# The last token block of the out- and down-projections computed one column half after the other, with three instead of two blocks' affine parts on GpSimd in the last normalisation

## The chip, the cores and the metric

The kernel runs on one core of a Trainium2 chip. The metric is the device time of one execution in microseconds (us); the median of 3 runs before the change is 1435.14 us (1434.94 to 1436.96).

The engines are TensorE (PE in the profile, PEld its weight loads), VectorE (DVE), ScalarE (ACT), GpSimd (POOL), and SyncE (SP), which issues all DMAs of this kernel. Each runs its own instructions in order and waits for the others by semaphores.

## What is computed

A trunk of two layers on 512 tokens with 1024 features: a token mixer (gated DeltaNet in layer 0, differential attention in layer 1) and a gated convolutional FFN in each layer, every one followed by a residual sum and a LayerNorm. Cut to what the change touches:

```python
def layer_norm(x, g, b):
    mu = jnp.mean(xf, -1, keepdims=True)
    var = jnp.mean(jnp.square(xf - mu), -1, keepdims=True)
    return ((xf - mu) * lax.rsqrt(var + LN_EPS)) * g + b

for i in range(DEPTH):
    m = gated_deltanet(x, ...) if i == 0 else diff_attention(x, ...)   # ends with  o @ w_out
    x = layer_norm(DEEPNORM_ALPHA * x + m, ln_mix_g[i], ln_mix_b[i])
    f = conv_ffn(x, w_up, conv_w, conv_b, w_down)                      # ends with  (silu(a) * b) @ w_down
    x = layer_norm(DEEPNORM_ALPHA * x + f, ln_ffn_g[i], ln_ffn_b[i])
```

## The kernel before

**Tiling.** The 512 tokens are four blocks of 128 (`tb` 0 to 3; `NT` is 4). A projection back to the model width (the two mixers' `w_out`, the two FFNs' `w_down`) makes 128 x 1024 sums for each block, in two PSUM banks: column half 0 and half 1, 512 columns each. The contraction runs over chunks `k` of 128: 8 in a mixer, 22 in a down-projection. Every product is computed as three matmuls, since weights and activations are each split into a high and a low part. One `unit` (lines 1592 to 1606) is one chunk for one block: three matmuls of 512 columns for each half, six in all.

**Weights.** A chunk of 512 KB is loaded by SP into one of two `raw` slots. ACT copies it into `w_hi` (L356, and L860 in `split_up`), DVE subtracts that to get `w_lo` (L361), and this frees the `raw` slot for SP's next load. `w_hi` and `w_lo` have four slots, so a chunk may only be split when the chunk that was in its slot has been used by all four token blocks. PE says so with the semaphore `chunk_done`, counted up by the last matmul of a chunk's half 1 in the last token block. After a mixer, ACT's `split_up(l, r)` for the first four chunks of `w_up` (r = 0 to 3) waits until `w_out`'s chunk r has been counted.

**Around the end of a mixer** (`mixer_rest` and `ffn_start` on PE, `mixer_out` on ACT and on DVE) each engine follows a written order. PE: the rest of block 2; the 8 units of block 3, with the transposes (`turn_out`, L1579) of the normalised block 0 after 18 matmuls of it and of block 1 after 30; then the first 256 tokens of three `w_up` tiles, the transposes of block 2, the first 256 tokens of the fourth tile, the transposes of block 3, and the other 256 tokens of the four tiles. ACT: deviations of blocks 0 and 1, `split_up` 0 and 1, the copies of the transposed blocks 0 and 1 to `x_hi` (L623), `split_up` 2, deviation of block 2, `split_up` 3, deviation of block 3, the copies of blocks 2 and 3. DVE: `stats` and `scaled` of blocks 0 and 1, `split` of the first chunk, `lo` of block 0 (`x_lo`, L1026), `split` of the second chunk, `lo` of block 1, `stats` of block 2, a `split`, `stats` of block 3, a `split`, `scaled` of blocks 2 and 3, `lo` of blocks 2 and 3.

**The normalisation** on DVE: `stats` is the residual sum of each half out of PSUM (L1297), the statistics of each half (L1301), and their aggregate (L1303). ACT takes the root (L831). `scaled` is either done by DVE alone (L1312 subtracts the mean and multiplies by `g`, L1314 is the reciprocal, L1321 multiplies by it and adds `b`, one half at a time), or, for blocks below `POOL_TB`, DVE only normalises (L1314, then L1317) and GpSimd multiplies by `g` and adds `b` (L588, L590). `POOL_TB = [0, 2, 0, 2]`: the two mixers' normalisations have none on GpSimd, the FFNs' have blocks 0 and 1.

**The end.** Blocks are finished in order; SP stores each (`tb` 0 and 1 after GpSimd, `tb` 2 as a whole after DVE, `tb` 3 in two halves) and then waits for all stores.

Of the kernel before, what the change touches and what calls it, by code (L numbers as in the profile page):

```python
# [40 lines left out]
NT = T // P  # L41
D = 1024
KT = D // P
HEADS = 8
# [3 lines left out]
JT = FFN // P  # L48
# [24 lines left out]
HELD = WS  # L73
# [1 line left out]
             [(0, 1), (2, 3), (4, 5), (6, 7)]]  # L75
TURN_BANKS = [OUT_BANKS[1], OUT_BANKS[0], OUT_BANKS[1], OUT_BANKS[2]]
UP_BANKS = [(0, 1, 2, 3), (0, 1, 4, 5)]
POOL_TB = [0, 2, 0, 2]


C_GDN_IN = 0
# [2 lines left out]
C_DOWN = [C_UP[0] + 2 * JT, 0]  # L84
# [14 lines left out]
BOTH = (0, 1)  # L99
# [45 lines left out]
def build(nc, a):  # L145
    ctx = ExitStack()
    with ctx:
# [15 lines left out]
        u_hi = sb("u_hi", [P, JT, T], F32R)  # L163
        u_lo = sb("u_lo", [P, JT, T], F32R)
# [34 lines left out]
        bn = sb("bn", [P, NT, 2, 6])  # L199
        mv = sb("mv", [P, NT, 2])  # L200
# [190 lines left out]
        def _(sp):  # L391
# [97 lines left out]
            load_up(1)  # L489
            load_gb(3)  # L490
            load_down(1)
            for tb in range(NT):
                rows_out = a["out"][0, tb * P:(tb + 1) * P, :]
                if tb < POOL_TB[3]:
                    sp.wait_ge(ln_pool, LP[3, "b", tb])
                    sp.dma_start(rows_out, x_tok[:, tb, :]).then_inc(stored, 16)
                elif tb < NT - 1:
                    sp.wait_ge(ln_dve, LN[3, "y", tb, 1])
                    sp.dma_start(rows_out, x_tok[:, tb, :]).then_inc(stored, 16)
                else:  # L500
                    for half in range(2):
                        c = slice(half * T, (half + 1) * T)
                        sp.wait_ge(ln_dve, LN[3, "y", tb, half])
                        sp.dma_start(rows_out[:, c], x_tok[:, tb, c]).then_inc(stored, 16)
# [4 lines left out]
        def _(pool):  # L509
# [72 lines left out]
            def affine(i):  # L582
                for tb in range(POOL_TB[i]):
                    y = x_tok[:, tb, :]
# [426 lines left out]
        def _(dve):  # L1011
# [36 lines left out]
            a_in, z = ab[:, 0, :, 0:HEADS], ab[:, 1, :, 0:HEADS]  # L1048
# [239 lines left out]
            def stats(i, tb):  # L1288

                def own(*key):  # L1290
                    dve.wait_ge(ln_dve, LN[i, *key])

                for half in range(2):
                    wait_done(dve, ST_OUT[i], tb, half)
                    z = x_tok[:, tb, half * T:(half + 1) * T]
                    psum = bank[OUT_BANKS[i][tb][half]][:, :]
                    nc.vector.scalar_tensor_tensor(z, z, ALPHA, psum, ALU.mult,  # L1297
                                                   ALU.add).then_inc(ln_dve, 1)
                for half in range(2):
                    own("z", tb, half)  # L1300
                    nc.vector.bn_stats(bn[:, tb, half, :], x_tok[:, tb, half * T:(half + 1) * T]).then_inc(ln_dve, 1)  # L1301
                own("bn", tb, 1)
                nc.vector.bn_aggr(mv[:, tb, :], bn[:, tb, :, :].rearrange("p a b -> p (a b)")).then_inc(ln_dve, 1)  # L1303
                own("mv", tb)

            def scaled(i, tb):

                y, mean, rstd = x_tok[:, tb, :], mv[:, tb, 0:1], std[:, tb:tb + 1]
                if tb >= POOL_TB[i]:
                    if tb == POOL_TB[i]:  # L1310
                        dve.wait_ge(gb_loaded, 32 * (i + 1))
# [261 lines left out]
        def _(pe):  # L1573
# [21 lines left out]
            def unit(i, tb, k, c, K, hi, lo, held, done, which=BOTH):  # L1595

                pe.wait_ge(lo_ready, c + 1)
                tok, (high, low) = slice(tb * P, (tb + 1) * P), chunk_at(c)
                for half in which:
                    out, cols = bank[OUT_BANKS[i][tb][half]][:, :], slice(half * T, (half + 1) * T)  # L1600
                    nc.tensor.matmul(out, hi[:, k, tok], high[:, cols], start=(k == 0), stop=False)  # L1601
                    nc.tensor.matmul(out, hi[:, k, tok], low[:, cols], start=False, stop=False)  # L1602
                    ins = nc.tensor.matmul(out, lo[:, k, tok], high[:, cols], start=False, stop=(k == K - 1))  # L1603
                    if held and half == 1:
                        ins.then_inc(chunk_done, 1)
                    elif done:
                        ins.then_inc(tb_done, 1)
# [28 lines left out]
            def mixer_unit(l, tb, k, which=BOTH):  # L1636
                unit(2 * l, tb, k, (C_GDN_OUT, C_ATT_OUT)[l] + k, HEADS, u_hi, u_lo, tb == NT - 1, k == HEADS - 1, which)
# [203 lines left out]
            def turn_out(i, tb):  # L1841

                if tb < POOL_TB[i]:
                    pe.wait_ge(ln_pool, LP[i, "b", tb])
                else:
                    pe.wait_ge(ln_dve, LN[i, "y", tb, 1])
                turn(i + 1, tb)
# [19 lines left out]
                    for r in range(4, 8):  # L1867
                        tile(C_UP[l], it, T_UP[l] // 2 + 2 * it + r // 2, r, r)

            def down_unit(l, tb, k, last_block=NT - 1):  # L1870
                unit(2 * l + 1, tb, k, C_DOWN[l] + k, JT, u_hi, u_lo, tb == last_block, k == JT - 1)

            def down(l):

                pe.wait_ge(f_dve, 1 + 4 * (JT * l + 1))
                for tb in (1, 2, 3):
                    down_unit(l, tb, 0, 0)
                pe.wait_ge(bank_read[0], T_UP[l] // 2 + JT + 1)
                pe.wait_ge(bank_read[1], T_UP[l] // 2 + JT + 1)
                down_unit(l, 0, 0, 0)  # L1880
                for k in range(1, JT - HELD):
                    pe.wait_ge(f_dve, 1 + 4 * (JT * l + k + 1))
                    for tb in range(NT):
                        down_unit(l, tb, k)
                for tb in range(NT):
                    for k in range(JT - HELD, JT):
                        if tb == 0:
                            pe.wait_ge(f_dve, 1 + 4 * (JT * l + k + 1))
                        if l == 0 and tb == NT - 1 and k == JT - HELD + 2:
                            turn_out(1, 0)  # L1890
                        down_unit(l, tb, k)

            def mixer_rest(l):

                for k in range(HELD + 1 - l, HEADS):
                    mixer_unit(l, 2, k)
                for k in range(HEADS):
                    if k in (3, 5):
                        turn_out(2 * l, k // 4)
                    mixer_unit(l, NT - 1, k)  # L1900

            mixer_unit(0, 1, HEADS - 2, (1,))
            for k in range(3):
# [7 lines left out]
            ffn_start(0)  # L1911
            ffn(0)
            down(0)


# [196 lines left out]


def norm_steps(i):
    stats = [[("z", tb, 0), ("z", tb, 1), ("bn", tb, 0), ("bn", tb, 1), ("mv", tb)] for tb in range(NT)]
    affine = [[("inv", tb), ("n", tb)] if tb < POOL_TB[i] else [("c", tb), ("inv", tb), ("y", tb, 0), ("y", tb, 1)]
              for tb in range(NT)]
    if i % 2 == 0:
        parts = [stats[0], stats[1], affine[0], affine[1], stats[2], stats[3], affine[2], affine[3]]
    else:  # L2120
        parts = [p for tb in range(NT) for p in (stats[tb], affine[tb])]
    return [(i, *key) for part in parts for key in part]
# [29 lines left out]
```

## Time and profile before

| | |
|---|---|
| median of 3 runs | 1435.14 us |
| span of the profiled execution (first to last instruction) | 1435.2 us |
| PE busy | 1399.5 us, 98% |
| DVE / ACT / POOL busy | 868.1 / 649.7 / 80.0 us |
| chain that ended last | PE 89%, DVE 7%, ACT 2% |
| first mixer's end | 404 to 438 us |
| first down-projection's end | 773 to 806 us |
| second mixer's end | 1042 to 1077 us |
| second down-projection's end, and the program's | 1405 to 1435 us |

The profile page gives the span as the profiled execution's time; the span agrees with the median to 0.1 us. Busy time is the time an instruction occupies its engine; an idle time in brackets behind a row is the wait just ahead of that instruction, with what ended it. Matmul rows overlap, so the distance between two starts tells how fast PE goes.

### The profile page before, as it was taken

The numbers are of one execution on the slowest core, as the hardware profiler recorded it, in microseconds if no ns is written. First come the engines' busy times: TensorE is split into PE (matmuls) and PEld (weight loads), VectorE is DVE, ScalarE is ACT, GpSimd is POOL, SyncE is SP. The second block draws the span as 40 slices with busy tenths as digits, with TensorE's granted clock in tenths as the row PEclk, the third lists the DMA queues.
The fourth block names the chain that finished last, engine by engine and source line by source line (L and its number), as shares of the span: only waits on it lengthen the run. The fifth ranks groups of instructions, "written<-read, shape, count | busy, mean of one in ns | idle before, by whom it ended". The sixth has DMA issues, their size and how long they took to land.

```text
span 1435.2 us, 20166 instructions
## 1 busy us (share of the span) xinstructions
PE 1399.5 (98%) x7042; PEld 1141.9 (80%) x7042; DVE 868.1 (60%) x1361; ACT 649.7 (45%) x1042; POOL 80.0 (6%) x92
## 2 busy tenths in 40 slices
PE   8999999999999999999999999999999999999997
PEld 7788788888788888888888776667688888888886
DVE  4766677666676666666424527777586666665226
ACT  4666566676334444444212235665424444443211
POOL 3000000000000000000002011111000000000002
PEclk9999999999999999999999999999999999999999
DMA  6212211121212333334322222121222333334231
GB/s 190 70 52 67 66 44 38 52 64 60 74 46 67 97 100 102 88 102 145 115 90 86 74 73 60 44 73 58 74 74 74 103 88 102 99 107 134 99 103 58
DMA packets 157726, 118.84 MB, mean 83 GB/s; under 512 B 5898, under 2 KB 145644, under 8 KB 157676
## 3 DMA queue, kind: packets, MB, share of 16 engines
q1 hardware_dynamic: 157676, 118.17, 27.4%
q8 instruction: 32, 0.52, 0.2%
q14 instruction: 18, 0.15, 0.0%
HBM read 116.04 MB, written 2.11 MB: 82 GB/s over the span
## 4 chain that ended last, share of the span: by engine, by line
PE 89%; DVE 7%; ACT 2%; issue 1%; DMA 1%; SPq 0%; DVEq 0%; ACTq 0%
PE bank L1613 16%; PE bank L1615 16%; PE bank L1614 15%; PE bank L1601 8%; PE bank L1603 8%; PE bank L1602 8%; PE bank L1672 4%; PE bank L1679 2%; PE bank L1987 1%; PE bank L1670 1%; PE bank L2005 1%; PE bank L1948 1%; PE bank L1579 1%; DVE w_lo L361 1%; DVE Tc L1137 1%
## 5 line engine op out<-in xcount | busy, mean ns | idle before, releaser
L1613 PE MATMUL bank<-x_hi,w_hi 128*128 128x512 f32 (+1 forms) x1160 | 459.7, 396 | 3.1 <-DVE x_lo L1026 2.0
L1615 PE MATMUL bank<-x_hi,w_lo 128*128 128x512 f32 (+1 forms) x1160 | 438.1, 378 | 0.0
L1614 PE MATMUL bank<-x_lo,w_hi 128*128 128x512 f32 (+1 forms) x1160 | 437.3, 377 | 0.0
L361 DVE TENSOR_TENSOR w_lo<-raw,w_hi 128x1024 fp32r<-128x1024 f32 x194 | 238.0, 1229 | 243.6 <-ACT w_hi L356 238.2
L356 ACT ACTIVATE w_hi<-raw 128x1024 fp32r<-128x1024 f32 x186 | 195.0, 1051 | 167.7 <-PE bank L1603 139.1
L1613 PEld LDWEIGHTS bank<-x_hi,w_hi 128*128 128x128 f32 x1160 | 219.4, 189 | 41.3 <-issue 4.1
L1615 PEld LDWEIGHTS bank<-x_hi,w_lo 128*128 128x128 f32 x1160 | 218.5, 188 | 41.2
L1614 PEld LDWEIGHTS bank<-x_lo,w_hi 128*128 128x128 f32 x1160 | 219.4, 189 | 35.9 <-issue 2.9
L1601 PE MATMUL bank<-w_hi,u_hi 128*128 128x512 f32 x416 | 164.7, 396 | 3.0 <-DVE w_lo L361 3.0
L1603 PE MATMUL bank<-w_hi,u_lo 128*128 128x512 f32 x416 | 162.5, 391 | 0.0
L1602 PE MATMUL bank<-w_lo,u_hi 128*128 128x512 f32 x416 | 162.4, 390 | 0.0
L1601 PEld LDWEIGHTS bank<-w_hi,u_hi 128*128 128x128 f32 x416 | 78.4, 188 | 19.3 <-DVE w_lo L361 3.2
L1603 PEld LDWEIGHTS bank<-w_hi,u_lo 128*128 128x128 f32 x416 | 78.4, 188 | 16.4
L1602 PEld LDWEIGHTS bank<-w_lo,u_hi 128*128 128x128 f32 x416 | 78.4, 189 | 16.3 <-issue 0.5
L909 ACT ACTIVATE u_hi<-acc_b 128x512 f32 (+1 forms) x44 | 27.8, 632 | 116.9 <-DVE acc_b L1438 116.9
L1082 DVE SCALAR_TENSOR_TENSOR scr<-bank,vec,scr 128x511 f32<-128x511 f32 (+2 forms) x72 | 53.7, 746 | 32.4 <-ACT scr L674 28.5
L906 ACT ACTIVATE acc_a<-acc_a 128x512 f32<-128x512 f32 x44 | 27.8, 632 | 78.8 <-DVE acc_a L1433 78.8
L588 POOL TENSOR_TENSOR x_tok<-x_tok,gb 128x1024 f32<-128x1024 f32 x4 | 9.6, 2389 | 818.2 <-DVE x_tok L1317 818.2
L902 ACT ACTIVATE acc_b<-bank,vec 128x512 f32<-128x512 f32 x44 | 34.2, 777 | 45.9 <-PE bank L1615 45.9
L1430 DVE SCALAR_TENSOR_TENSOR acc_b<-bank,vec,acc_b 128x511 f32<-128x511 f32 x44 | 33.0, 749 | 36.1 <-ACT acc_b L902 36.1
L1441 DVE TENSOR_TENSOR u_lo<-acc_b,u_hi 128x512 f32 (+1 forms) x44 | 30.5, 693 | 39.9 <-ACT u_hi L909 39.9
L902 ACT ACTIVATE acc_a<-bank,vec 128x512 f32<-128x512 f32 x44 | 34.2, 777 | 22.4 <-PE bank L1615 22.4
(292 smaller groups left out, 1791.5 us busy)
## 6 DMA issues: line engine op xcount, KB each, us to landing
raw<-in_ffn_w_up SPq DMA_DIRECT2D x88, 512.0 KB, 3.8
raw<-in_ffn_w_down SPq DMA_DIRECT2D x44, 512.0 KB, 3.2
raw<-in_gdn_w_in SPq DMA_DIRECT2D x32, 512.0 KB, 4.1
raw<-in_diff_w_in SPq DMA_DIRECT2D x24, 512.0 KB, 3.7
raw<-in_gdn_w_out SPq DMA_DIRECT2D x8, 512.0 KB, 3.2
raw<-in_diff_w_out SPq DMA_DIRECT2D x8, 512.0 KB, 3.3
x_tok<-in_x SPq DMA_DIRECT2D x4, 512.0 KB, 5.9
ROW<-decay_rows SPq DMA_DIRECT2D x8, 256.0 KB, 3.1
```

The source lines that it names most:

```text
L356: nc.scalar.activation(w_hi[:, s, :], raw[:, (base + r) % RAW, :], ACT.Copy).then_inc(hi_ready, 1)
L361: nc.vector.tensor_tensor(w_lo[:, s, :], raw[:, (base + r) % RAW, :], w_hi[:, s, :].bitcast(F32), ALU.subtract).then_inc(lo_ready, 1)
L902: nc.scalar.activation(acc, b[:, :], ACT.Identity, bias=fcb(l, t), scale=fcw(l, 2, t)).then_inc(f_act, 1)
L1082: ins = nc.vector.scalar_tensor_tensor(acc[:, sh:T], bank[r % 2][:, 0:T - sh], gcw(3 - sh, i * 8 + h), acc[:, sh:T], ALU.mult, ALU.add)
L1430: nc.vector.scalar_tensor_tensor(acc[:, 1:T], b[:, 0:T - 1], fcw(l, 1, t), acc[:, 1:T], ALU.mult, ALU.add).then_inc(f_dve, 1)
L1601: nc.tensor.matmul(out, hi[:, k, tok], high[:, cols], start=(k == 0), stop=False)
L1602: nc.tensor.matmul(out, hi[:, k, tok], low[:, cols], start=False, stop=False)
L1603: ins = nc.tensor.matmul(out, lo[:, k, tok], high[:, cols], start=False, stop=(k == K - 1))
L1613: nc.tensor.matmul(out, hi, x_hi[:, k, cols], start=(k == 0), stop=False)
L1614: nc.tensor.matmul(out, hi, x_lo[:, k, cols], start=False, stop=False)
L1615: ins = nc.tensor.matmul(out, lo, x_hi[:, k, cols], start=False, stop=last)
L1672: ins = nc.tensor.matmul(out, lhsT(n), rhs(n), start=True, stop=True)
```

## The change

Three edits.

1. PE's order in the last block (`tb` 3): in both mixers and for the last four chunks of both down-projections, all chunks for half 0 come first, then all chunks for half 1. The number of matmuls stays, and the transposes that stand inside the block stay behind as many matmuls of it as before: 18 and 30 in a mixer, 12 in the first down-projection.
2. DVE's `stats` for block 3: sum and statistics of half 0, then sum and statistics of half 1, in place of both sums and then both statistics.
3. `POOL_TB[3]` from 2 to 3: in the last normalisation GpSimd takes the affine part of block 2 too. SP stores blocks in the order 0, 1, 3, 2.

```diff
-POOL_TB = [0, 2, 0, 2]
+POOL_TB = [0, 2, 0, 3]
...
-            for tb in range(NT):
+            for tb in (0, 1, 3, 2):
                 rows_out = a["out"][0, tb * P:(tb + 1) * P, :]
...
+                if tb == NT - 1:
+                    for half in BOTH:
+                        summed(half)
+                        measured(half)
+                else:
+                    for half in BOTH:
+                        summed(half)
+                    for half in BOTH:
+                        measured(half)
...
-                for tb in range(NT):
+                for tb in range(NT - 1):
                     for k in range(JT - HELD, JT):
                         if tb == 0:
                             pe.wait_ge(f_dve, 1 + 4 * (JT * l + k + 1))
-                        if l == 0 and tb == NT - 1 and k == JT - HELD + 2:
-                            turn_out(1, 0)
                         down_unit(l, tb, k)
+                for half in BOTH:
+                    if l == 0 and half == 1:
+                        turn_out(1, 0)
+                    for k in range(JT - HELD, JT):
+                        down_unit(l, NT - 1, k, NT - 1, (half,))
...
-                for k in range(HEADS):
-                    if k in (3, 5):
-                        turn_out(2 * l, k // 4)
-                    mixer_unit(l, NT - 1, k)
+                for half in BOTH:
+                    for k in range(HEADS):
+                        if (half, k) in ((0, 6), (1, 2)):
+                            turn_out(2 * l, half)
+                        mixer_unit(l, NT - 1, k, (half,))
```

PE at the first mixer's last block (bank5 is its half 0, bank7 its half 1; `w_hi`, `w_lo` are chunks 0 to 3 in turn). Before, the first chunk:

```order
L1601 MATMUL bank5<-w_hi,u_hi 128x512 [waits lo_ready]
L1602 MATMUL bank5<-w_lo,u_hi 128x512
L1603 MATMUL bank5<-w_hi,u_lo 128x512
L1601 MATMUL bank7<-w_hi,u_hi 128x512
L1602 MATMUL bank7<-w_lo,u_hi 128x512
L1603 MATMUL bank7<-w_hi,u_lo 128x512
```

This is the first chunk, both halves; the next chunk follows in the same way. PE at the same place after the change, from the end of half 0 (chunks 6 and 7) into half 1 (chunk 0):

```order
L1612 MATMUL bank5<-gdn_hi2_124,u_hi 128x512 [waits lo_ready]
L1613 MATMUL bank5<-gdn_lo2_128,u_hi 128x512
L1614 MATMUL bank5<-gdn_hi2_124,u_lo 128x512
L1612 MATMUL bank5<-gdn_hi3_125,u_hi 128x512 [waits lo_ready]
L1613 MATMUL bank5<-gdn_lo3_129,u_hi 128x512
L1614 MATMUL bank5<-gdn_hi3_125,u_lo 128x512
L1612 MATMUL bank7<-w_hi,u_hi 128x512 [waits lo_ready]
L1613 MATMUL bank7<-w_lo,u_hi 128x512
L1614 MATMUL bank7<-w_hi,u_lo 128x512
```

Chunk 0 is complete, and counted in `chunk_done`, after the 6th matmul of the block before, and after the 27th now.

DVE at the program's end, where `x_tok` is the residual stream and bn, mv, std are the statistics. Before, from block 2's aggregate to block 3's:

```order
L1303 BN_AGGR mv<-bn 128x2 [waits ln_dve]
L1312 SCALAR_TENSOR_TENSOR x_tok<-x_tok,mv,gb 128x1024 [waits gb_loaded,ln_dve]
L1314 RECIPROCAL std<-std 128x1 [waits ln_act]
L1321 SCALAR_TENSOR_TENSOR x_tok<-x_tok,std,gb 128x512 [waits ln_dve]
L1321 SCALAR_TENSOR_TENSOR x_tok<-x_tok,std,gb 128x512
L1297 SCALAR_TENSOR_TENSOR x_tok<-x_tok,bank 128x512 [waits tb_done]
L1297 SCALAR_TENSOR_TENSOR x_tok<-x_tok,bank 128x512 [waits chunk_done]
L1301 BN_STATS bn<-x_tok 128x6 [waits ln_dve] x2
```

and after the change, from the same aggregate to block 3's subtraction (here L1323):

```order
L1314 BN_AGGR mv<-bn 128x2 [waits ln_dve]
L1325 RECIPROCAL std<-std 128x1 [waits ln_act,ln_dve]
L1328 TENSOR_SCALAR x_tok<-x_tok,mv,std 128x1024 [waits ln_dve]
L1297 SCALAR_TENSOR_TENSOR x_tok<-x_tok,bank 128x512 [waits tb_done]
L1302 BN_STATS bn<-x_tok 128x6 [waits ln_dve]
L1297 SCALAR_TENSOR_TENSOR x_tok<-x_tok,bank 128x512 [waits chunk_done]
L1302 BN_STATS bn<-x_tok 128x6 [waits ln_dve]
L1314 BN_AGGR mv<-bn 128x2 [waits ln_dve]
L1323 SCALAR_TENSOR_TENSOR x_tok<-x_tok,mv,gb 128x1024 [waits gb_loaded,ln_dve]
```

Block 2's three large operations became one, and block 3's first statistics moved ahead of its second sum. On GpSimd a third pair of L588 and L590 stands at the end.

## Rows read from the trace of the kernel before

**Rows 1.** The page, the chain of work that ended last, by engine.

```profile
PE 89%; DVE 7%; ACT 2%; issue 1%; DMA 1%; SPq 0%; DVEq 0%; ACTq 0%
```

**Rows 2.** Timeline, ACT, first mixer's end: start us, us, operation [idle before <-releaser].

```profile
412.63 1.06 ACT L860 ACTIVATE w_hi<-raw 128x1024 fp32r<-128x1024 f32 x1 [1.64 <-PE bank L1603]
...
419.35 1.08 ACT L623 ACTIVATE x_hi<-bank 128x512 fp32r<-128x512 f32 x2 [2.53 <-PE bank L1579]
422.54 1.06 ACT L860 ACTIVATE w_hi<-raw 128x1024 fp32r<-128x1024 f32 x1 [2.10 <-DMA raw<-in_ffn_w_up]
```

**Rows 3.** Timeline, DVE, the same stretch.

```profile
416.14 1.22 DVE L361 TENSOR_TENSOR w_lo<-raw,w_hi 128x1024 fp32r<-128x1024 f32 x1
417.28 1.28 DVE L1026 TENSOR_TENSOR x_lo<-bank,x_hi 128x512 fp32r<-128x512 f32 x2
...
419.98 1.29 DVE L1026 TENSOR_TENSOR x_lo<-bank,x_hi 128x512 fp32r<-128x512 f32 x2 [0.28 <-ACT x_hi L623]
421.18 1.28 DVE L1297 SCALAR_TENSOR_TENSOR x_tok<-x_tok,bank 128x512 f32<-128x512 f32 x2
...
428.97 1.28 DVE L1312 SCALAR_TENSOR_TENSOR x_tok<-x_tok,mv,gb 128x1024 f32<-128x1024 f32 x1
...
430.36 1.41 DVE L1321 SCALAR_TENSOR_TENSOR x_tok<-x_tok,std,gb 128x512 f32<-128x512 f32 x2
```

**Rows 4.** Timeline, PE, the same stretch; L1579 are the transposes of one block.

```profile
412.15 0.39 PE L1603 MATMUL bank<-w_hi,u_lo 128*128 128x512 f32 x1
...
417.80 0.39 PE L1603 MATMUL bank<-gdn_hi,u_lo 128*128 128x512 f32 x1
...
432.35 1.04 PE L1579 MATMUL bank<-ident,x_tok 128*128 128x128 f32 x8
...
438.10 0.38 PE L1613 MATMUL bank<-x_hi,w_hi 128*128 128x256 f32 x1 [0.97 <-DVE x_lo L1026]
```

**Rows 5.** Timeline, second mixer's end: ACT's first split and DVE's end of block 2.

```profile
1051.58 1.06 ACT L860 ACTIVATE w_hi<-raw 128x1024 fp32r<-128x1024 f32 x1 [3.00 <-PE bank L1603]
...
1069.32 1.41 DVE L1321 SCALAR_TENSOR_TENSOR x_tok<-x_tok,std,gb 128x512 f32<-128x512 f32 x2
```

**Rows 6.** Timeline, PE, two of its longest waits.

```profile
794.25 0.50 PE L1601 MATMUL bank<-v_hi,x_hi 128*128 128x512 f32 x1 [1.89 <-DVE x_lo L1026]
...
1013.74 0.79 PE L1601 MATMUL bank<-w_hi,u_hi 128*128 128x512 f32 x1 [3.02 <-DVE w_lo L361]
```

**Rows 7.** Windows: stretch, us, busy us of each engine, granted clock of PE, DMA.

```profile
793.00:799.00 6.00, 4.75 (x15) 3.76 (x16) 5.97 (x9) 0.55 (x1) 0.00 (x0) 0.72 0.40 126
...
1012.00:1017.00 5.00, 3.26 (x10) 2.40 (x12) 2.82 (x4) 0.40 (x2) 0.00 (x0) 0.66 0.48 144
...
436.00:442.00 6.00, 5.03 (x43) 4.79 (x42) 1.29 (x2) 1.81 (x3) 0.00 (x0) 1.00 0.01 3
```

**Rows 8.** Timeline, the program's end, by engine: PE, GpSimd, DVE, SP.

```profile
1426.43 0.39 PE L1603 MATMUL bank<-w_hi,u_lo 128*128 128x512 f32 x1
...
1422.23 2.40 POOL L590 TENSOR_TENSOR x_tok<-x_tok,gb 128x1024 f32<-128x1024 f32 x1
...
1423.58 2.14 DVE L1312 SCALAR_TENSOR_TENSOR x_tok<-x_tok,mv,gb 128x1024 f32<-128x1024 f32 x1
...
1427.16 1.28 DVE L1297 SCALAR_TENSOR_TENSOR x_tok<-x_tok,bank 128x512 f32<-128x512 f32 x2
...
1429.91 1.28 DVE L1312 SCALAR_TENSOR_TENSOR x_tok<-x_tok,mv,gb 128x1024 f32<-128x1024 f32 x1
...
1432.08 0.99 SPq L504 DMA_DIRECT2D out_x<-x_tok  x2
```

**Rows 9.** One line's instructions, L1317: duration ns min/median/max, first and last start.

```profile
L1317 DVE TENSOR_SCALAR x_tok<-x_tok,mv,std x4: 811/881/2284, 777.7 to 1418.7; 128x1024 f32<-128x1024 f32 x4
```

**Rows 10.** DMA of the last 18 us: issues by line, KB each, median us to landing.

```profile
out_x<-x_tok SPq DMA_DIRECT2D x3, 512.0 KB, 2.7
out_x<-x_tok SPq DMA_DIRECT2D x2, 256.0 KB, 2.1
```

More of the change, by code:

```diff
@@ L1291, in own, with summed @@
                     dve.wait_ge(ln_dve, LN[i, *key])
-                for half in range(2):
+                def summed(half):
                     wait_done(dve, ST_OUT[i], tb, half)
@@ L1298, in stats, with measured @@
                                                    ALU.add).then_inc(ln_dve, 1)
-                for half in range(2):
+                def measured(half):
                     own("z", tb, half)
                     nc.vector.bn_stats(bn[:, tb, half, :], x_tok[:, tb, half * T:(half + 1) * T]).then_inc(ln_dve, 1)
+                if tb == NT - 1:
[7 more added lines that the diff above has]
+                        measured(half)
                 own("bn", tb, 1)
@@ L1868, in ffn, with down_unit @@
                         tile(C_UP[l], it, T_UP[l] // 2 + 2 * it + r // 2, r, r)
-            def down_unit(l, tb, k, last_block=NT - 1):
-                unit(2 * l + 1, tb, k, C_DOWN[l] + k, JT, u_hi, u_lo, tb == last_block, k == JT - 1)
+            def down_unit(l, tb, k, last_block=NT - 1, which=BOTH):
+                unit(2 * l + 1, tb, k, C_DOWN[l] + k, JT, u_hi, u_lo, tb == last_block, k == JT - 1, which)
             def down(l):
@@ L2114, in norm_steps @@
 def norm_steps(i):
-    stats = [[("z", tb, 0), ("z", tb, 1), ("bn", tb, 0), ("bn", tb, 1), ("mv", tb)] for tb in range(NT)]
+    stats = [[("z", tb, 0), ("z", tb, 1), ("bn", tb, 0), ("bn", tb, 1), ("mv", tb)] for tb in range(NT - 1)]
+    stats.append([(name, NT - 1, half) for half in BOTH for name in ("z", "bn")] + [("mv", NT - 1)])
     affine = [[("inv", tb), ("n", tb)] if tb < POOL_TB[i] else [("c", tb), ("inv", tb), ("y", tb, 0), ("y", tb, 1)]
```

## The prediction, made before the changed kernel ran

> **What bounds the kernel now.** I read the page first. The chain of work that ended last is PE for 89% [rows 1], so time is lost only where PE waits, or in the tail after its last matmul. Then I read the timelines of the four places that the change touches, engine by engine, and asked at each who is late.
>
> At the end of a mixer PE does not wait for the last block's normalisation at all. DVE ends block 2 at 430.36 + 1.41 = 431.77 [rows 3], and PE comes to that block's transposes at 432.35 [rows 4]: 0.58 us of slack. The only wait near is 0.97 us behind the last transposes [rows 4]. DVE itself stands in an unbroken row of work from 416.14 on [rows 3]; what it has to do is fixed by its order, not by when the sums arrive.
>
> At the program's end DVE is the bound. PE's last matmul starts at 1426.43, DVE sums block 3 from 1427.16 and subtracts its mean at 1429.91, and SP issues the last stores from 1432.08 [rows 8].
>
> **The change part by part.**
>
> *PE's order in the last block of a mixer.* The matmuls are the same, and the transposes stay behind the same number of them, so PE itself gains and loses nothing. But the order moves the moment at which chunks are counted as used. Before, `w_out`'s chunk 0 is done with the 6th matmul of the block, which starts at 412.15 [rows 4]; ACT's first `split_up` starts at 412.63 [rows 2], 0.48 us later, so that count is what it waits for. Now chunk 0 is done with the 27th matmul. The slots do not move, and the 27th starts at 417.80 [rows 4]; ACT's split then starts at 418.28 and ends, at 1.06 us each [rows 2], at 419.34. That is 5.65 us later than before.
>
> Queued behind it on ACT are the second split (its chunk is counted 0.7 us after the first, inside the first split's time) and the copies of the transposed blocks 0 and 1. They begin at about 418.28 + 2 x 1.0 = 420.3 in place of 415.7 and 419.35 [rows 2]. DVE, in its own order, comes to the subtraction of that split at 416.14 [rows 3] and must now wait until 419.38: 3.24 us. From there: subtraction until 420.5; `x_lo` of block 0 cannot start until 0.63 us after ACT's copy begins (419.98 against 419.35, [rows 2, 3]), so at 420.9; 1.20 for it, 1.14 for the next split, 1.20 for `x_lo` of block 1 (the pitches of [rows 3]): the statistics of block 2 start at 424.45 in place of 421.18, 3.27 us late. The wait of 0.28 before the second `x_lo` [rows 3] disappears and pays for most of the new 0.4.
>
> *The order of DVE's statistics in block 3.* A pair of sums or statistics takes 1.28 us, less than twice one, since the second starts while the first drains [rows 3]. Statistics that wait for the sum just ahead of them lose about 0.1 us each: 0.2 us, between 0 and 0.3. It lies inside DVE's row, ahead of the end of block 2. That end was 421.18 to 431.77, 10.59 us, and comes at 424.45 + 10.59 + 0.2 = 435.24. What the halves were to gain here, an earlier sum, is worth nothing: DVE reaches block 3 at about 428, four us after its last matmul.
>
> PE comes to the transposes of block 2 at 432.35, or up to 0.3 us later because its first `w_up` tile has to wait a little for `x_lo` of block 1. It now waits until 435.3: **3.0 us** lost, in a wait of about 2.6 us. A second cover is thin: the third `w_up` chunk is loaded only after DVE's first subtraction, and landed at 422.54 [rows 2]; 3.24 us later it is split at 426.9, and DVE wants it at 427.2. If that load takes 0.3 us longer than before, the excess is added.
>
> *PE's clock.* After the wait of 1.89 us the granted clock was 0.72 on average over six us (it sat at 1.2 GHz for most of it), a loss of 0.28 x 6 = 1.7 us; after 3.02 us it was 0.66 over five, again 1.7; after 0.97 us it stayed at 1.00, 2.4 GHz [rows 4, 6, 7]. The new wait of 2.6 us lies between two that were followed by a fall. I take 1.6 us, since part of the slow time may fall into the wait itself; the bounds are 0 and 1.7.
>
> Each mixer thus loses 3.0 + 1.6 = 4.6 us. The second repeats the first: its first split (1051.58) and its end of block 2 (1069.32) stand 38.95 and 38.96 us behind the first's [rows 2, 3, 5]. Two mixers: **9.2 us**.
>
> *The first down-projection.* Block 2 is summed before the new order begins, the transposes stay behind 12 matmuls of block 3, and the wait of 1.89 us there ends with `x_lo` of block 1 [rows 6], which stands ahead of block 3's statistics on DVE. I take nothing; the 0.2 us of the statistics is the upper bound.
>
> *The end.* DVE loses block 2's three large operations, of which the first alone took 2.14 us in place of 1.28 [rows 8], and gets one tensor_scalar of 0.81 us [rows 9]. It starts near 1424.2 and ends near 1425.2 (1425.0 to 1425.4). Block 3's first sum and statistics fit in front of PE's last release, which with the 0.48 of above is 1426.9. From sum to subtraction took 1429.91 - 1427.16 = 2.75 us for both halves [rows 8]; with one half done, 1.6: DVE is ready to subtract at 1428.5, 1.4 us earlier.
>
> It will hardly be able to. GpSimd's two operations on block 2, 2.40 us each [rows 8], now run from 1425.3 to 1430.1. The subtraction reads two operands from SBUF, and the one that started at 1423.58 while L590 ran until 1422.23 + 2.40 = 1424.63 ended at 1425.72, which is 1.09 us behind GpSimd's end: as if it had begun only then [rows 8]. So block 3's subtraction ends at 1430.1 + 1.1 = 1431.2, where it ended before (1431.19). The gain of 1.4 is eaten. The Trainium skill (SBUF — State Buffer, "Who interferes with whom") speaks against this edit: a VectorE instruction with two SBUF inputs contends with a GpSimd instruction that reads SBUF. Taken as an exclusive lock this gives 1431.2; taken as the fixed excess of that row, 0.86 us, the subtraction would end at 1430.7, half a us better.
>
> Behind the two half stores, issued by 1432.08 + 0.99 = 1433.07 as before [rows 8], SP now issues the 512 KB of block 2, which used to leave five us earlier. Alone it would land at 1433.07 + 2.7 = 1435.8, 0.9 us behind the last half before (1432.74 + 2.1 = 1434.84); queued behind that half it adds twice the 0.6 us that 512 KB takes over 256 KB [rows 10], 1.2 us. I take **1.2 us**. If DVE were not held, the halves would leave 1.4 us earlier and the end would come out even: bounds -0.1 and 1.3.
>
> The sum on the profiled execution, whose span of 1435.2 is the median to 0.1 us: 1435.2 + 9.2 + 1.2 = **1445.6 us**.
>
> **The rivals.**
>
> *The clock stays up* in both mixers. For it: a wait ends after 2.6 us at most, and 0.97 us brought no fall. Against it: 1.89 us did. Then 1435.2 + 6.0 + 1.2 = 1442.4; with one fall, 1444.0.
>
> *The later count is covered, so the kernel is not slower.* The place is ACT's `split_up` 0. If ACT or DVE were held there by something else, or the count came by 415.3 (418.28 less the 3.0 us lost), PE would find block 2 ready. Only the end would be left: 1435.1 to 1436.5, by whether GpSimd holds the subtraction. Against it stands the 0.48 us between the 6th matmul and the split in the first mixer, and the split's wait that ends with PE in both [rows 2, 5].
>
> *A second stall in the mixers.* The third chunk lands late, or the slow clock meets the next wait: another 1 to 1.5 us each, 1448.
>
> *Faster.* Only if DVE is not held at the end and the count is covered, and then by too little to measure: I give it almost nothing. That the change does not do what it says is not in doubt for the order; that the early sum brings nothing in the mixers is part of the forecast.
>
> **How the numbers follow.** The forecast, waits in both mixers with a fall of the clock in each, 0.60, 1444 to 1447. Clock up in one or both 0.20. Covered 0.11. Second stall 0.08. Faster 0.01. The range leaves out the covered case and the outer half of the second stall: 1441 to 1448. A measurement of this kernel can tell about 0.2%, 2.9 us, from no change. Slower by more than that: 0.60 + 0.20 + 0.08 = 0.88; within: 0.11; faster: 0.01.
>
> **What would show it.** In the profile after: L860's first split about 6 us later against the block's first matmul; DVE's first subtraction behind a wait of some 3 us for `w_hi`; PE idle some 2.6 us before the transposes of block 2 in both mixers, with a granted clock of 0.5 behind; at the end the subtraction of block 3 lasting over 2 us beside GpSimd's last operation, and the 512 KB store landing last. The forecast is wrong if the first split keeps its distance of some 1.6 us from the block's start, or if PE shows no wait ahead of block 2's transposes.

## The result and the profile after

The changed kernel takes 1442.45 us, median of 5 runs (1441.44 to 1444.22), beside 1435.14 us for the kernel before in the same comparison: a ratio of 1.0053, 95% interval 1.0040 to 1.0066. Run a second time, beside the last of the experiments, it took 1443.91 us (1442.92 to 1444.90) beside 1435.00, ratio 1.0061 (1.0047 to 1.0075). It is slower by 7 to 9 us; forecast were 1445.6 us, range 1441 to 1448.

The span of the profiled execution is 1440.7 us, the time of that same run 1442.45: the time is the span plus 1.75 us. By the same offset the profile of before, span 1435.2, belongs to its run of 1436.96 us, the slowest of the three.

**First mixer's end**, the timelines of ACT, DVE and PE of the changed kernel (start us, us, operation, idle before and its releaser). The line numbers behind the edit are 11 higher.

```profile
417.11 2.01 ACT L860 ACTIVATE w_hi<-raw 128x1024 fp32r<-128x1024 f32 x2 [7.29 <-PE bank L1614]
419.03 2.03 ACT L623 ACTIVATE x_hi<-bank 128x512 fp32r<-128x512 f32 x4
...
418.20 1.23 DVE L361 TENSOR_TENSOR w_lo<-raw,w_hi 128x1024 fp32r<-128x1024 f32 x1 [3.15 <-ACT w_hi L860]
...
423.18 1.27 DVE L1297 SCALAR_TENSOR_TENSOR x_tok<-x_tok,bank 128x512 f32<-128x512 f32 x2
...
432.60 1.41 DVE L1332 SCALAR_TENSOR_TENSOR x_tok<-x_tok,std,gb 128x512 f32<-128x512 f32 x2
...
417.54 1.04 PE L1590 MATMUL bank<-ident,x_tok 128*128 128x128 f32 x8
...
434.06 1.09 PE L1590 MATMUL bank<-ident,x_tok 128*128 128x128 f32 x8 [2.40 <-DVE x_tok L1332]
...
439.36 1.03 PE L1590 MATMUL bank<-ident,x_tok 128*128 128x128 f32 x8
```

This execution reaches the place 1.17 us earlier than the one of before (the transposes of block 1: 417.54 here, 418.71 there), so times are compared with that shift. ACT's first split stood behind its wait for PE until 417.11, 5.65 us later than in [rows 2]. DVE waits 3.15 us for it. Block 2's sum starts 3.17 us late (423.18), block 2 ends 3.41 us late (434.01), and PE waits 2.40 us ahead of block 2's transposes, where it had waited for nothing [rows 4]: the transposes start 2.88 us later against those of block 1. By those of block 3 (439.36) the distance has grown by another 1.57 us, for the granted clock was low in between.

The windows of the same execution (stretch, us, busy us of PE, its weight loads, DVE, ACT, GpSimd, then PE's granted clock, DMA share and GB/s) show where the clock fell and where not:

```profile
434.00:440.00 6.00, 5.94 (x38) 5.94 (x39) 3.89 (x7) 1.09 (x3) 0.00 (x0) 0.72 0.09 26
797.00:803.00 6.00, 5.51 (x28) 4.70 (x29) 5.86 (x9) 0.62 (x3) 0.00 (x0) 1.00 0.46 154
1075.00:1081.00 6.00, 4.84 (x40) 4.60 (x40) 4.77 (x8) 2.15 (x4) 0.00 (x0) 1.00 0.18 53
```

A clock of 0.72 behind the first mixer's wait, most of the stretch at 1.2 GHz, and 1.00 (2.4 GHz throughout) behind the second's and in the first down-projection. The waits ahead of these stretches, on PE's timeline:

```profile
797.49 0.50 PE L1612 MATMUL bank<-v_hi,x_hi 128*128 128x512 f32 x1 [1.42 <-DVE x_lo L1026]
...
1075.50 1.09 PE L1590 MATMUL bank<-ident,x_tok 128*128 128x128 f32 x8 [2.39 <-DVE x_tok L1332]
```

The second mixer's wait is the first's to 0.01 us. In the down-projection the wait of [rows 6] is 1.42 instead of 1.89, with 0.21 before it, and this time no fall follows.

**The program's end**, timelines of PE, DVE, GpSimd and SP of the changed kernel:

```profile
1430.71 0.39 PE L1614 MATMUL bank<-w_hi,u_lo 128*128 128x512 f32 x1
...
1428.45 1.00 DVE L1328 TENSOR_SCALAR x_tok<-x_tok,mv,std 128x1024 f32<-128x1024 f32 x1
1429.37 0.67 DVE L1297 SCALAR_TENSOR_TENSOR x_tok<-x_tok,bank 128x512 f32<-128x512 f32 x1
...
1432.82 2.58 DVE L1323 SCALAR_TENSOR_TENSOR x_tok<-x_tok,mv,gb 128x1024 f32<-128x1024 f32 x1
...
1431.98 2.34 POOL L590 TENSOR_TENSOR x_tok<-x_tok,gb 128x1024 f32<-128x1024 f32 x1
...
1436.29 1.00 SPq L504 DMA_DIRECT2D out_x<-x_tok  x2
1437.33 0.46 SPq L496 DMA_DIRECT2D out_x<-x_tok  x1
```

DVE is ready to subtract 2.11 us after the last matmul (1432.82 against 1430.71), where it was 3.48 in [rows 8]: 1.37 us won. The subtraction then lasts 2.58 us and ends at 1435.40, 1.08 us behind GpSimd's L590 (1434.32). The half stores are issued 5.58 us after the last matmul, before the change 5.65: the gain is gone, and 512 KB now follow behind them.

The **tail**, from the start of PE's last matmul to the span's end, is a measure that what happened earlier does not disturb. It was 1435.2 - 1426.43 = 8.77 us and is 1440.7 - 1430.71 = 9.99: 1.22 us more. It repeats: 9.99 to 10.03 us in the four profiles of this case with the new end, 8.76 to 8.82 in the four with the old one.

So the two spans differ by -1.17 (up to the first mixer's end) + 2.88 + 1.57 (first mixer) - 1.63 (first down-projection, chiefly the fall that did not come) - 0.33 (from there to the second mixer) + 2.88 (second mixer) + 0.08 + 1.22 (tail) = 5.5 us. The kernel's own part of that is 2 x 2.88 + 1.22 = 7.0; the rest comes and goes with the execution, as the runs below show.

### The profile page after: what moved, and what is told of

The parts are those of the page before. It is cut to its first block, busy times and chain, and to the rows that moved or that the text cites. A ratio compares the mean times of both kernels' runs of the same rounds, so it can differ in the third digit from the quotient of the medians.

```text
span 1440.7 us, 20167 instructions
## 1 busy us (share of the span) xinstructions
PE 1399.2 (97%) x7042; PEld 1139.8 (79%) x7042; DVE 866.4 (60%) x1359; ACT 649.1 (45%) x1042; POOL 85.0 (6%) x94
## 3 DMA queue, kind: packets, MB, share of 16 engines
HBM read 116.04 MB, written 2.11 MB: 82 GB/s over the span
## 4 chain that ended last, share of the span: by engine, by line
PE 87%; DVE 8%; ACT 3%; issue 1%; DMA 1%; SPq 0%; DVEq 0%; ACTq 0%
PE bank L1624 15%; PE bank L1626 15%; PE bank L1625 15%; PE bank L1612 8%; PE bank L1614 8%; PE bank L1613 8%; PE bank L1683 3%; PE bank L1690 2%; PE bank L2002 2%; PE bank L1681 1%; PE bank L2020 1%; DVE w_lo L361 1%; PE bank L1963 1%; DVE Tc L1137 1%; DVE step_c L1134 1%
## 5 line engine op out<-in xcount | busy, mean ns | idle before, releaser
L588 POOL TENSOR_TENSOR x_tok<-x_tok,gb 128x1024 f32<-128x1024 f32 x5 | 12.0, 2395 | 827.8 <-DVE x_tok L1328 827.8
```

## The experiments

In each group all kernels ran on one chip beside the kernel before, whose median was 1435.03, 1434.99 and 1435.00 us.

### The mixers' order put back

In the changed kernel, the mixers alone as they were:

```diff
-                for half in BOTH:
-                    for k in range(HEADS):
-                        if (half, k) in ((0, 6), (1, 2)):
-                            turn_out(2 * l, half)
-                        mixer_unit(l, NT - 1, k, (half,))
+                for k in range(HEADS):
+                    if k in (3, 5):
+                        turn_out(2 * l, k // 4)
+                    mixer_unit(l, NT - 1, k)
```

> The changed kernel with the mixers' last block in its old order (all else as changed). Theory 1, the later count of the chunks in the mixers is the main cost: TensorE shows no wait ahead of the transposes of block 2 (2.39 us in both mixers of the changed kernel), and only the end is left, about 1.2 us over the kernel before, 5 to 7 us under the changed kernel. Theory 2, the end (GpSimd's third block and the late store) and the new order of sums cost most of it: the time stays within 2 us of the changed kernel.

Measured: 1436.88 us, ratio 1.0012 (1.0003 to 1.0021). On PE's timeline no wait is left ahead of block 2's transposes, only the one behind block 3's that was always there:

```profile
436.50 0.38 PE L1624 MATMUL bank<-x_hi,w_hi 128*128 128x256 f32 x1 [0.97 <-DVE x_lo L1026]
```

The tail is 10.02 us, as in the changed kernel. So the mixers' order carries all but some 1.9 us of the loss (0.4 to 3.0 by the interval). The end's 1.22 us lie within that; the rest is not told from noise.

### The mixers' order alone

The kernel before with only that edit, the other way round.

> The kernel before with only the mixers' last block in the new order; sums, down-projections and the end are the old ones. Theory 1: a wait of 2.2 us (2.39 less the 0.2 us of the reordered statistics) ahead of block 2's transposes in both mixers, 2.7 us lost in each, and 1.7 us more for each mixer behind whose wait the clock falls: 5.4 to 8.8 us over the kernel before. Theory 2: less than 2 us over the kernel before.

Measured: 1441.19 us, ratio 1.0035 (1.0023 to 1.0047), tail 8.76 us as before the change. PE's timeline:

```profile
435.33 1.09 PE L1579 MATMUL bank<-ident,x_tok 128*128 128x128 f32 x8 [2.16 <-DVE x_tok L1321]
...
1076.63 1.09 PE L1579 MATMUL bank<-ident,x_tok 128*128 128x128 f32 x8 [2.15 <-DVE x_tok L1321]
```

The waits are 0.24 us shorter than in the changed kernel. Here DVE still takes both sums and then both statistics; the 0.2 us that the prediction gave to the new order of the statistics, inside DVE's row, is this difference. The two single edits add up: 6.2 and 1.9 us over the kernel before, beside 7.3 and 8.9 for all of it.

### The late count without the order

The kernel before, PE's order untouched; ACT's split waits for four counts more:

```diff
-                act.wait_ge(chunk_done, c - HEADS + 1)
+                act.wait_ge(chunk_done, c - HEADS + 5)
```

> The kernel before, TensorE's order untouched; only ScalarE's splits of the first four up-projection chunks wait for four chunks more of the out-projection, so the first split is released behind the 30th matmul of the last block in place of the 6th (in the changed kernel: the 27th). Theory 1, the count alone is the cause: the first split starts some 6.3 us later than before, VectorE waits some 3.8 us at it, TensorE waits some 2.9 us ahead of block 2's transposes: 3.3 us lost in each mixer, and 1.7 us more where the clock falls, so 6.6 to 10 us over the kernel before. Theory 3, TensorE's new order itself costs (one bank written 24 times in a row, or sums read later): no loss here, the time of the kernel before.

Measured: 1443.61 us, ratio 1.0059 (1.0046 to 1.0073). PE's timeline at the first mixer:

```profile
424.55 0.36 PE L1613 MATMUL bank<-x_hi,w_hi 128*128 128x256 f32 x1 [2.12 <-DVE x_lo L1026]
...
435.56 1.09 PE L1579 MATMUL bank<-ident,x_tok 128*128 128x128 f32 x8 [0.67 <-DVE x_tok L1321]
```

PE, with its order untouched, loses 2.12 + 0.67 = 2.79 us, as much as under the change: it is the split's date that costs, not the order in which the columns are summed. The place was not as expected. Most of the wait stands ahead of the first `w_up` tile, since the second split starts 2.25 us behind the first here (417.55 and 419.80 on ACT), while the changed kernel does both in 2.01 us, and `x_lo` of block 1, which that tile needs, is queued behind it on DVE. In this profile the clock fell behind that wait in both mixers (0.72 over the six us behind it), which fits a time above that of the order alone, in whose profile it fell behind one.

### The splits queued later

The changed kernel; ACT and DVE take the splits behind the copies and the statistics that were stuck behind them (ACT's part; DVE's is moved in the same way):

```diff
                 deviation(i, 1)
-                split_up(l, 0)
-                split_up(l, 1)
                 hi(j, 0)
+                split_up(l, 0)
                 hi(j, 1)
-                split_up(l, 2)
+                split_up(l, 1)
                 deviation(i, 2)
+                split_up(l, 2)
```

> The changed kernel, with the splits moved back in ScalarE's and VectorE's written order, behind the copies of the transposed blocks and block 2's statistics, so that nothing that TensorE needs soon stands behind the late count. Theory 1: no wait over 0.5 us ahead of block 2's transposes although the chunks are counted as late as in the changed kernel; only the end is left, about 1.2 us over the kernel before. Theory 3, the order itself costs: still 5 us or more over the kernel before.

Measured: 1436.39 us, ratio 1.0007 (0.9998 to 1.0016). DVE's timeline at the first mixer:

```profile
415.59 1.29 DVE L1026 TENSOR_TENSOR x_lo<-bank,x_hi 128x512 fp32r<-128x512 f32 x2
416.80 1.27 DVE L1297 SCALAR_TENSOR_TENSOR x_tok<-x_tok,bank 128x512 f32<-128x512 f32 x2
...
419.55 1.22 DVE L361 TENSOR_TENSOR w_lo<-raw,w_hi 128x1024 fp32r<-128x1024 f32 x1
```

Block 2's sum starts at 416.80 in place of 423.18, the first split is still as late as the count makes it, and PE does not wait for block 2. The new order of the matmuls is thus free for PE, as the prediction had it; the loss was the count together with what is queued behind the split.

### Two blocks on GpSimd again

The changed kernel with `POOL_TB = [0, 2, 0, 2]` and the stores in the order 0, 1, 2, 3.

> The changed kernel with the third edit alone undone: block 2's affine part is back on DVE and the blocks are stored in the order 0, 1, 2, 3. The mixers are left as changed. Theory: the mixers' waits (2.40 and 2.39 us ahead of block 2's transposes) stay, and the 1.2 us of the end go, so the time is about 1.2 us under the changed kernel (0.7 to 1.7) and some 6 us over the kernel before. Rival: the end costs nothing in itself, since DVE's sum by halves and GpSimd's third block cancel; then the time is that of the changed kernel within 0.4 us.

Measured: 1441.71 us, ratio 1.0043 (1.0030 to 1.0056). The tail is 9.01 us, 0.98 under that of the changed kernel and 0.24 over that of before. DVE's timeline at the end:

```profile
1434.41 0.68 DVE L1297 SCALAR_TENSOR_TENSOR x_tok<-x_tok,bank 128x512 f32<-128x512 f32 x1
...
1437.41 1.28 DVE L1323 SCALAR_TENSOR_TENSOR x_tok<-x_tok,mv,gb 128x1024 f32<-128x1024 f32 x1
```

From the first sum to the subtraction it takes 3.00 us, where [rows 8] have 1429.91 - 1427.16 = 2.75. With block 2 on DVE the engine comes to block 3 after PE's last matmul, and then sum and statistics by halves are a loss of a quarter of a us. GpSimd's third block without the halves was not run. The interval of this time, and of the next two, overlaps with that of the changed kernel: it is the tails that tell these runs apart.

### The stores in order

The changed kernel, GpSimd's third block kept, one line put back:

```diff
-            for tb in (0, 1, 3, 2):
+            for tb in range(NT):
```

> The changed kernel with only the order of the stores put back to 0, 1, 2, 3; GpSimd keeps its third block. Theory: the subtraction of block 3 still lasts about 2.6 us, held by GpSimd, but the 512 KB of block 2 leave first, at GpSimd's end (about 2 us ahead of the halves), and the half stores end the program as before the change: about 1 us under the changed kernel. Rival: SP stands at block 2's store until GpSimd is done, and its issue of two transfers delays the halves: no gain, or up to 1 us lost.

Measured: 1441.20 us, ratio 1.0047 (1.0034 to 1.0060); tail 8.74 us. DVE and SP at the end:

```profile
1432.88 2.58 DVE L1323 SCALAR_TENSOR_TENSOR x_tok<-x_tok,mv,gb 128x1024 f32<-128x1024 f32 x1
...
1428.97 5.76 SPq L496 DMA_DIRECT2D out_x<-x_tok  x2
1436.34 0.99 SPq L504 DMA_DIRECT2D out_x<-x_tok  x2
```

The first SP row holds the stores of blocks 1 and 2. The subtraction is held for just as long, and yet 1.25 us of tail are gone: SP has issued block 2's store by 1434.73, 1.6 us before it issues the halves. So the whole 1.22 us come from the last place of that store. What GpSimd's hold costs is that nothing is won: the tail is that of before, within 0.1 us.

### Block 3's sums kept in PSUM

The changed kernel; for the last block the sum is written into its bank, the statistics read it there, and the subtraction is two instructions of 512 columns:

```diff
+                        src = bank[OUT_BANKS[i][tb][half]][:, :]
...
-                    nc.vector.scalar_tensor_tensor(y, y, mean, gb[:, 0, :], ALU.subtract, ALU.mult)
+                        for half in BOTH:
+                            nc.vector.scalar_tensor_tensor(y[:, c], bank[OUT_BANKS[i][tb][half]][:, :], mean,
+                                                           gb[:, 0, c], ALU.subtract, ALU.mult)
```

> The changed kernel, but block 3's last sums are written back into their PSUM banks, the statistics read them there, and the subtraction is two instructions of 512 columns that read one operand from PSUM and one from SBUF, in place of one of 1024 columns with both from SBUF. Theory (an instruction of DVE with two operands in SBUF does not proceed while GpSimd's does): the two take about 0.7 us each and no longer end behind L590; the halves are issued about 1.2 us earlier. The end of the program is then set by GpSimd's block 2 (stored behind L590), some 1 us earlier than in the changed kernel. Rival (GpSimd's operation holds DVE whatever it reads, or the long duration has another cause): the subtraction again ends about 1.1 us behind L590, and the time stays.

Measured: 1442.19 us, ratio 1.0050 (1.0038 to 1.0063); tail 8.83 us. GpSimd and DVE at the end:

```profile
1432.35 2.34 POOL L590 TENSOR_TENSOR x_tok<-x_tok,gb 128x1024 f32<-128x1024 f32 x1
...
1433.20 1.41 DVE L1330 SCALAR_TENSOR_TENSOR x_tok<-bank,mv,gb 128x512 f32<-128x512 f32 x2
...
1435.50 0.99 SPq L504 DMA_DIRECT2D out_x<-x_tok  x2
1436.54 0.46 SPq L496 DMA_DIRECT2D out_x<-x_tok  x1
```

Both subtractions are done at 1434.61, before GpSimd ends at 1434.69, in 1.41 us instead of 2.58. The halves are issued 4.43 us after the last matmul in place of 5.58, 1.15 us earlier. So this subtraction is held by GpSimd when it takes both its large operands from SBUF, and not with one of them in PSUM. The Trainium skill (SBUF — State Buffer, "Who interferes with whom") calls the ports that the two share an exclusive lock. The subtraction that ended 1.08 us behind GpSimd, and these two that did not wait, agree with it.

The edit also changed the width, from one instruction of 1024 columns to two of 512. The trace of the kernel before shows that the width is not the reason, and that another kind of instruction is held as well (DVE and GpSimd, two places):

```profile
361.12 1.46 DVE L1185 TENSOR_TENSOR TM<-DD,level 128x512 f32<-128x512 f32 x1
...
360.75 1.28 POOL L576 TENSOR_TENSOR QD<-qT,ER 128x512 f32<-128x512 f32 x1 [33.53 <-ACT ER L718]
...
781.78 2.28 DVE L1317 TENSOR_SCALAR x_tok<-x_tok,mv,std 128x1024 f32<-128x1024 f32 x1
...
781.12 2.39 POOL L590 TENSOR_TENSOR x_tok<-x_tok,gb 128x1024 f32<-128x1024 f32 x1
```

L1185 is 512 columns wide with both operands from SBUF, takes 0.69 us in its other seven places, and here ends 0.55 us behind GpSimd's L576. L1317 has one large operand from SBUF, takes 0.81 us alone ([rows 9] have its 2.28), and also ends 0.55 us behind GpSimd. In the changed kernel's last block 2 this costs it 1.00 us in place of 0.81. The statistics, with one operand from SBUF too, take 0.69 us beside GpSimd as without it. What L1317 has that they lack was not tried.

### The first down-projection

The kernel before, the low part of block 1 ahead of the scaling of block 2 on DVE:

```diff
                 stats(i, 2)
-                scaled(i, 2)
                 if l == 0:
                     lo(j, 1)
+                scaled(i, 2)
+                if l == 0:
                     split(C_V + 2)
```

> The kernel before with one other edit: in the first down-projection DVE makes the low part of the transposed block 1 (L1026) ahead of the scaling of block 2, not behind it. Theory: PE's wait of 1.89 us at 794 ends with that low part and with nothing else, so it goes (0.3 us or less), and with it the fall of the clock behind it where there was one: 1.9 to 3.6 us under the kernel before. Rival: block 2's scaling comes later by what was moved ahead of it, PE finds block 2 not ready, and the wait only moves to its transposes: within 0.5 us of the kernel before.

Measured: 1434.41 us, ratio 0.9998 (0.9989 to 1.0006): the rival. The wait of 1.89 us is gone, but on PE's timeline there is 0.88 us further on:

```profile
801.93 1.09 PE L1580 MATMUL bank<-ident,x_tok 128*128 128x128 f32 x8 [0.88 <-DVE x_tok L1321]
```

With 0.27 and 0.24 at the two places ahead of it, 1.39 us of waits are left. That is 0.5 us less, and yet nothing is won. From the transposes of block 0 (783.31) to the wait of 1.70 us that ends at 852.43 in the next mixer PE takes 69.12 us. The kernel before takes 70.13 in its profile, with a fall of the clock in between. The nine profiles with its order of `lo` here and without that fall take 68.5 to 68.6. So the edit costs PE some 0.5 us, and what it can win is that the clock does not fall. The granted clocks of the runs fit this: 0.9964 on average here, 0.9954 for the kernel before beside it, and 0.001 of 1433 us is some 1.4 us (an estimate).

### What the runs left standing, together

The changed kernel with the mixers' order put back, the stores in order, the sums of block 3 in PSUM and the low part first.

> A version put together from what the runs so far left standing: the changed kernel with the old order in the mixers' last block, the stores in order, block 3's last sums kept in PSUM, and in the first down-projection the low part of block 1 ahead of the scaling of block 2. Theory: no wait of PE at the mixers' ends; the tail (last matmul to the span's end) was 8.77 us before the change, its half stores were issued 5.65 us after the last matmul and 4.43 with the sums in PSUM, so the tail comes to about 7.6 us, 1.1 less; the low part first gave 0.6. Together about 1.7 us under the kernel before, 1433.3. Rival: the 512 KB of block 2, which GpSimd ends 3.6 us after the last matmul, still land last or share the queues with the halves, so the tail stays at 8.7: within 0.7 us of the kernel before.

Measured: 1434.02 us (1432.90 to 1434.91), ratio 0.9990 (0.9981 to 0.9999): about 1 us under the kernel before, and 8 to 10 under the changed one. The tail is 1433.0 - 1424.95 = 8.05 us, 0.72 less than before, not 1.1:

```profile
1426.26 2.34 POOL L590 TENSOR_TENSOR x_tok<-x_tok,gb 128x1024 f32<-128x1024 f32 x1
...
1429.38 0.99 SPq L504 DMA_DIRECT2D out_x<-x_tok  x2
```

and from the view of DMA issues (KB each, median us to landing) of its last 20 us:

```profile
out_x<-x_tok SPq DMA_DIRECT2D x2, 256.0 KB, 2.6
```

The halves are issued 4.43 us after the last matmul, as with the sums in PSUM, but land in 2.6 us where [rows 10] have 2.1: block 2's 512 KB, which GpSimd ends at 1428.60, were issued just ahead of them. This lies between the theory and its rival. Of the 1.1 us that the theory gave to the tail, 0.72 came, and the late landing of the halves takes the rest: 2.6 in place of 2.1 us. That block 2's store is the reason fits the times and was not tried by itself. The 0.6 us that the theory took from the low part are not on PE's row here either: the stretch measured above takes 68.88 us, 0.3 more than in the nine profiles.

### The changed kernel once more

No edit.

> The changed kernel once more, as it is, on the chip of the run beside it: where does the clock fall? Theory of the prediction (a fall behind each wait of 2.4 us): granted clock 0.5 behind both mixers' waits. Rival, from the profiles so far (a fall behind 7 of 12 such waits, behind 10 of 10 of 3.02 us, behind none of 16 under 1.65 us): it falls behind one of them or none as well, from one execution to the next, while the waits stay at 2.39 to 2.41 us. The time is again 1.0045 to 1.0060 of the kernel before.

Measured: 1443.91 us, ratio 1.0061 (1.0047 to 1.0075); tail 9.99 us. PE's waits and the windows behind them:

```profile
435.87 1.09 PE L1590 MATMUL bank<-ident,x_tok 128*128 128x128 f32 x8 [2.40 <-DVE x_tok L1332]
...
1077.84 1.09 PE L1590 MATMUL bank<-ident,x_tok 128*128 128x128 f32 x8 [2.41 <-DVE x_tok L1332]
```

```profile
435.00:441.00 6.00, 4.84 (x40) 4.60 (x40) 4.76 (x9) 1.78 (x4) 0.00 (x0) 1.00 0.22 65
1077.00:1083.00 6.00, 4.84 (x40) 4.60 (x40) 4.76 (x9) 1.80 (x4) 0.00 (x0) 1.00 0.22 66
1015.00:1021.00 6.00, 5.16 (x12) 2.77 (x12) 1.92 (x2) 1.77 (x6) 0.00 (x0) 0.51 0.55 174
```

The same waits, and no fall behind either; behind the wait of 3.02 us at 1015 it fell as always, and for longer (0.51 over six us; [rows 7] have 0.66 over five). The rival holds: waits belong to the kernel, falls behind waits of this length to the execution.

## Why the prediction came out as it did

**The later count** (5.65 us, DVE's wait of 3.24, block 2's sum late by 3.27, PE losing 3.0 in a wait of 2.6): borne out, with 5.65, 3.15, 3.17, 2.88 and 2.40. That it is the count, and what is queued behind the split, is shown from both sides: the late count alone costs 2.79 us a mixer, the splits queued later give it back, the order of the matmuls alone is free.

**The clock, 1.6 us in each mixer, is the step that failed.** The forecast had a fall behind both waits as the likeliest case, at 0.60; the profile of after has it in one, that is, the rival at 1444.0 in which one of the two falls. The size of a fall was right (1.57). What was wrong is the rule drawn from two waits of [rows 6], that one of 2.6 us is followed by a fall because one of 1.89 was. Over all twelve profiles a wait of 2.10 to 2.41 us was followed by a fall in 7 of 14 cases (below), in the changed kernel's first profile behind one mixer and not behind the other, and 0.8 us a mixer, half of the 1.6, would have been the value to take. What decides it stays open.

**The span as the median, a second step mis-sized.** The prediction set the span of 1435.2 equal to the median. The time of a run is its span plus 1.75 us, so the sum made against that execution should have ended 1.75 us higher, at 1447.3; the profiled execution was 1.8 us slower than the median run. The two cancel in the number forecast, and that is luck.

**The first down-projection, nothing:** no effect of the change is to be seen, but not for want of variation. Its wait, with the short one ahead of it, is 1.9 us in four profiles (before, the late count, sums in PSUM, the changed kernel again) and 1.6 to 1.7 in six, kernels with and without its edit in both groups. The fall behind it, which the sum left in place, was there in the profile of before alone.

**The end, 1.2 us:** 1.22 measured, by the three steps as given: DVE ready 1.37 us earlier (1.4 forecast), held until 1.08 us behind GpSimd, the 512 KB last (1.22 to 1.25). (The tensor_scalar ahead of it, put at 0.81 us, took 1.00, held in the same way.) Of the two readings of the hold, the wait for GpSimd's end is the right one: the excess is 2.58 - 1.28 = 1.30 us here, not the 0.86 of [rows 8], and only the distance from GpSimd's end is the same in both. Sums by halves, on the other hand, cost 0.24 us where DVE comes late, which the prediction had only for the mixers.

**The rivals.** Covered: excluded by the waits. A second stall: the third chunk's split followed without a new wait of DVE. The clock staying up: true of one mixer in one profile and of both in the other. From the parts, 7.0 us lie in the waits and the tail, and half a fall per mixer adds 1.6. The measured 7.3 and 8.9 us stand on both sides of that 8.6. Their distance is about what the clock makes of it: the five runs of the first measurement have a mean granted clock of 0.9948, the five of the second 0.9938, and 0.001 of 1441 us is 1.4 us (an estimate).

## What to carry to other kernels

When the order of matmuls is changed, look at what is counted behind them: a sum done half by half finishes its first operand at 9/16 of the block, not at 1/8, and whoever waits for that operand's slot holds up all that is queued behind it on its engine. Work given to GpSimd at the very end should be over before VectorE's last instruction with two SBUF operands (here it ended 1.08 us behind GpSimd's; the tensor_scalar L1317 was held too), and the largest store should not be the last one issued (here 1.2 us). Compare two profiles from a landmark on (here the last matmul, or the transposes ahead of the change) and use the time's distance from the span, for the span of one execution is not the median.

## What was not expected of the hardware

The fall of the clock behind a wait is not settled by the wait's length alone. In the twelve profiles of this case, counted by PE's granted clock in the few us behind each wait, the first 20 us of the program, in which PE waits for its first loads, left out:

```
wait of PE, us     profiles' waits   followed by a fall
1.34 to 1.64             18                 0
1.70                     12                 6
1.89 to 1.91              4                 1
2.10 to 2.41             14                 7
3.02                     12                12
```

The group of 1.70 is one place of the program, seen in all twelve profiles, and so is that of 3.02. What decides between 1.70 and 2.41 us is open: no run was made to vary it. The fall itself differs too: in the six us behind the wait of 3.02 the granted clock was 0.72 to 0.76 in eight profiles and 0.50 to 0.52 in four (the splits later, two blocks on GpSimd, all together, the changed kernel again).
